# Two fused transformer blocks on one core: the small block inverses move from VectorE to GpSimd, and the work around them is reordered

## The chip, the core and the metric

The kernel runs on one core of a Trainium2 chip, in fp32 throughout. The metric is the time of one execution on the device in microseconds; the time of a kernel is the median of its runs. The engines are called as in the profile: PE (TensorE), DVE (VectorE), ACT (ScalarE), POOL (GpSimd) and SP (SyncE, which here only issues DMAs, in the order of its queue).

## The reference, cut to what matters

A sequence of 528 tokens of width 1024 goes through a gated delta net layer (GDN), a latent attention layer, and then a second block (gated linear attention, differential attention and a SwiGLU, all modulated by a condition vector). The change lies in the GDN and in one product of the second block:

```python
def gdn_mixer(...):            # 8 query/key heads, 16 value heads, causal convolution of width 4
    ...                        # in chunks: the delta rule needs, for each chunk and value head,
                               # the inverse of (1 + strictly triangular matrix of decayed k.k products)
def adaln_params(cond, w_mod, b_mod):
    return jnp.split(jax.nn.silu(cond) @ w_mod + b_mod, 6, axis=-1)
```

`w_mod` is 1024 x 6144. This product has nothing to do with the GDN; it is cut into 24 pieces of 256 columns and done beside it.

## The kernel before, in words

The GDN runs in eight passes (0 to 7), one for each pair of value heads that shares a query/key head. A chunk is 88 tokens (six chunks), so each pass has `MATS` = 12 triangular matrices of 88 x 88. A pass has two halves:

- `invert(i)` inverts the 12 matrices: first their diagonal blocks of 16 x 16, then, with PE products, blocks of 32 (the products of L2948 and L2956), 64 and 88.
- `scan(i)` goes through the six chunks in order, with short chains from PE to DVE and back.

Between these, PE does what the orders `beside(i, l, part)` and `scan_side(i)` say: the projections of the next pass in steps of one k (the dense items q, k, v, z, L2808), transposes of v and k (`natural`, L2834), the mean rows of the last pass (`ms`) and the modulation products of the condition vector, three items a pass: m0, m1, m2 (`modulate`, L2857). All three use weight slot 3, so the load of the next one (`mod_weights`, L2644, 1 MB) can be issued only when PE is done with the one before (`used`).

The diagonal blocks take a way through HBM. DVE makes the matrix (`pair_decays`, `pair_betas`), SP writes its diagonal blocks out in six DMAs (L2662) and reads them back as 72 partitions of one block each (L2665). DVE's `block_inverses` then does 28 small chained steps on 72 partitions and 14 to 56 elements (L3498 and L3500), SP writes the result out (`inverses_out`, L2669) and reads it back in six DMAs (`inverses_in`, L2676), and `start_inverse` (L3508, L3509) makes the two operands of L2948 of it.

All DMAs of this part stand in one queue, SP's, and a wait in it holds up everything behind: in `inverses_out(i)` SP waits for DVE's last block step, and behind it stand the load for m1, `inverses_in`, the mean rows and the load for m2. The weight loads of the next pass (`qk_weights`, `v_weights`, `z_weights`) are in the same queue. The other engines' queues are just as strictly in order, and ACT takes PE's items out of PSUM in the order in which PE makes them.

Before pass 0 the gate rows (`grow`) are written to HBM in six DMAs and are read back for each pass; the first pair matrix goes out behind them.

Of the kernel before, what the change touches and what calls it, by code (L numbers as in the profile page):

```python
# [13 lines left out]
ALU = mybir.AluOpType  # L14
# [15 lines left out]
QK_HEADS, V_HEADS = 8, 16  # L30
# [116 lines left out]
for _name, _n in (("pre0", 8), ("pre1", 8), ("post0", 8), ("post1", 8), ("kvn", 8), ("n1g", 8), ("n2g", 8),  # L147
# [20 lines left out]
 "gde": ("invP", 24), "kdd_d": ("invT", 80), "fo0": ("nd_in", 128), "fo1": ("nu_out", 128), "fi_mm": ("egb_d", 8), "fi0": ("nu_in", 768), "fi1": ("sv_d", 8), "snap_d": ("conv", 32),  # L168
# [33 lines left out]
def two_blocks(nc, t):  # L202

    ctx = ExitStack()
    with ctx:
# [147 lines left out]
        def beside(i, l, part):  # L353
            nxt = i + 1 < QK_HEADS
            def q(name, a, b):
                if nxt:
                    return [(name, i + 1, a, b)]
                row = {"qa": ("w0a", 0), "qb": ("w0a", 6), "ka": ("w0b", 0), "kb": ("w0b", 6)}[name]
                return [(row[0], i, row[1] + 3 * a // 4, row[1] + 3 * b // 4)]
            v0 = lambda h, a, b: [("v0" + h, i + 1, a, b)] if nxt else [("z0" + h, i, a, b)]  # L360
            own = lambda name: [(name, i, 0, 1)]
            out = lambda name: [(name, i - 1, 0, 1)] if i > 0 else []
            return {(1, 0): q("qa", 0, 4) + own("v0na"), (1, 1): q("qa", 4, 8) + out("ms") + own("m0") + own("v0nb"),
                    (2, 0): q("qb", 0, 4) + own("v1na"), (2, 1): q("qb", 4, 8) + own("v1nb"),
                    (3, 0): q("ka", 0, 4) + own("m1"), (3, 1): q("ka", 4, 8) + (own("mt") if i == FOLDS[0] else []),
                    (4, 0): q("kb", 0, 4) + own("kna"), (4, 1): q("kb", 4, 8) + own("knb"),
                    (5, 0): v0("a", 0, 4), (5, 1): v0("a", 4, 8), (6, 0): own("m2") + v0("b", 0, 4),
                    (6, 1): v0("b", 4, 8)}[l, part]
# [54 lines left out]
        def bounded_no(n):  # L423
# [11 lines left out]
            sg_d nd_in nu_out fo_mm xo_d out_st sq0_sum csil_z rev rr km_d h_in sqs_d""".split()  # L435
# [3 lines left out]
        def up(name, n):  # L439

            return s[name], n + REUSED.get(name, (None, 0))[1] + (name in CREDITED)
# [2182 lines left out]
        def _(sp):  # L2624
# [33 lines left out]
            def pairs_out(n):  # L2658
                sp.wait_ge(*up("nprep", n + 1))
                for q in range(NB16):  # L2660
                    x, w = blocks(q)
                    sp.dma_start(pair16[:, x, 0:w].rearrange("m j i -> j m i"),  # L2662
                                 NT[x].rearrange("p (m n) -> p m n", m=MATS)[:, :, x]).then_inc(s["nd_out"], 16)
                sp.wait_ge(*up("nd_out", 16 + 16 * NB16 * (n + 1)))
                sp.dma_start(W16, pair16.rearrange("m (q j) i -> (m q) (j i)", q=NB16)).then_inc(s["nd_in"], 16)  # L2665
# [5 lines left out]
            def inverses_in(n):  # L2671
# [17 lines left out]
            used("v1b", 0)  # L2689
            v_weights(1)  # L2690
            sp.wait_ge(*up("csil_z", 2))
            sp.dma_start(pair16.rearrange("m r i -> (m r i)").rearrange("(p n) -> p n", p=NB16 * B16), Kc[:, 0:MATS * B16])\
                .then_inc(s["nd_out"], 16)
            sp.wait_ge(*up("act_g", 8))
# [3 lines left out]
            sp.wait_ge(*up("nd_out", 16))  # L2698
            pairs_out(0)
            for i in range(QK_HEADS):  # L2700
# [4 lines left out]
                inverses_out(i)  # L2705
                used("m0", i)
                mod_weights(i, 1)
                inverses_in(i)
# [21 lines left out]
                if i + 1 < QK_HEADS:  # L2730
                    pairs_out(i + 1)
                    used("z1b", i)
                    z_weights(i + 1)
# [351 lines left out]
        def _(act):  # L3085
# [164 lines left out]
            def invert(i):  # L3250
# [3 lines left out]
                natural("v0na", i)  # L3254
                if nxt:
                    raw("qa", n)
                if i > 0:
                    mean_rows(i - 1)
                mod_row("m0", i)
# [7 lines left out]
                mod_row("m1", i)  # L3267
                if nxt:
                    decays(n)
                    raw("ka", n)  # L3270
                if i == FOLDS[0]:
                    mod_cols(i)
# [56 lines left out]
            pair_decay(0)  # L3329
# [5 lines left out]
            square(0)  # L3335
            raw("v0a", 0)
# [20 lines left out]
            b2_act(act)  # L3357


        @block.vector  # L3360
        def _(dve):
# [129 lines left out]
            def block_inverses(n):  # L3491

                dve.wait_ge(*up("nd_in", 16 * (n + 1)))
                w = W16.rearrange("p (j i) -> p j i", i=B16)
                for k in range(B16 - 2, 0, -1):
                    x, y, size = slice(0, k), slice(k + 1, B16), B16 - 1 - k
                    o = outer[:, 0:k * size].rearrange("p (j i) -> p j i", i=size)
                    dve_link(V.tensor_tensor(o, w[:, x, k:k + 1].broadcast_to([MATS * NB16, k, size]),  # L3498
                                             w[:, k:k + 1, y].broadcast_to([MATS * NB16, k, size]), ALU.mult))
                    ins = V.tensor_tensor(w[:, x, y], w[:, x, y], o, ALU.subtract)  # L3500
                    if k > 1:
                        dve_link(ins)
                ins.then_inc(s["sv_d"], 1)

# [47 lines left out]
            def invert(i):  # L3552
# [3 lines left out]
                if i > 0:  # L3556
                    block_inverses(i)
# [6 lines left out]
                if i == 0:  # L3564
                    block_inverses(i)
# [93 lines left out]
            convolve(0, 0)  # L3659
            for name in ("g0a", "g0b", "g1a", "g1b"):  # L3660
                exponent(name, 0)
            bounded(0)
            convolve(1, 0)
# [64 lines left out]
```

## Time and profile before

| | |
|---|---|
| median of 3 runs | 2043.51 us (2036.27 to 2043.71) |
| the profiled execution | 2040.18 us |
| its span | 2038.4 us |
| granted PE clock, mean | 0.993 |
| PE busy | 1984.3 us, 97% |
| DVE busy | 1055.9 us, 52% |
| ACT busy | 618.0 us, 30% |
| POOL busy | 0.2 us |

The span is that of the profiled execution from its first to its last instruction. Busy time is summed over the whole span; the GDN with its eight passes is the first 650 us of it. "Idle before" in a timeline row is the time for which that engine had nothing to do ahead of this instruction, with the engine or DMA that ended the wait. Of one fp32 matmul the profile shows two instructions.

### The profile page before, as it was taken

To read this page: it belongs to the slowest core of one execution; us is meant where nothing else is said; L and a number is where in the kernel's file an instruction comes from. 1 tells how busy PE (TensorE), PEld (TensorE's weight loads), DVE (VectorE), ACT (ScalarE), POOL (GpSimd) and SP (SyncE) were. 2 spreads that over 40 slices of the span, in tenths; PEclk is the share of its full clock that TensorE was granted. 3 is DMA by queue.
4 is the path that set the end of the run, shared out by engine and by line. 5 is a ranking of instruction groups with operands and counts; after the bars stand their busy time and mean duration, and the time that the engine had idled before them with its cause. 6 is when DMAs were issued, how large, how long until landed. Compare 5 with 4: busy or idle time off the path is not lost.

```text
span 2038.4 us, 30646 instructions
## 1 busy us (share of the span) xinstructions
PE 1984.3 (97%) x12760; PEld 1519.2 (75%) x12760; DVE 1055.9 (52%) x2283; ACT 618.0 (30%) x1263; POOL 0.2 (0%) x4
## 2 busy tenths in 40 slices
PE   8799999999999999999999999999999999999999
PEld 6587787778778886767765575765775688888888
DVE  4565665666663135665563146643477464566522
ACT  4243333333422224444443134322355210000000
POOL 0000000000000000000000000000000000000000
PEclk9899999999999999999999999999999999999999
DMA  5324333333352521111212322110101133333140
GB/s 172 102 84 131 111 110 106 109 117 101 94 145 59 150 78 32 36 34 34 68 41 63 85 87 63 44 43 21 42 21 42 42 93 109 90 96 83 58 134 21
DMA packets 219332, 160.62 MB, mean 79 GB/s; under 512 B 34211, under 2 KB 213307, under 8 KB 218939
## 3 DMA queue, kind: packets, MB, share of 16 engines
q1 hardware_dynamic: 219195, 158.67, 26.7%
q8 instruction: 101, 1.65, 0.3%
q14 instruction: 36, 0.29, 0.0%
HBM read 155.28 MB, written 3.37 MB: 78 GB/s over the span
## 4 chain that ended last, share of the span: by engine, by line
PE 87%; DVE 6%; DMA 4%; ACT 1%; issue 1%; SPq 0%; DVEq 0%; ACTq 0%
PE PS L2808 14%; PE PS L2043 13%; PE PS L2053 7%; PE PS L932 5%; PE PS L1793 4%; PE PS L872 4%; PE PS L1795 3%; PE PS L495 3%; DMA ring<-in_w_mod 3%; PE PS L1798 3%; PE PS L1968 3%; PE PS L472 2%; PE PS L1001 2%; PE PS L914 2%; PE PS L915 2%; PE PS L3017 1%
## 5 line engine op out<-in xcount | busy, mean ns | idle before, releaser
L2808 PE MATMUL PS<-hn_all,ring 128*128 128x264 f32 x1536 | 394.1, 393 | 0.0
L2808 PEld LDWEIGHTS PS<-hn_all,ring 128*128 128x128 f32 x1536 | 280.0, 191 | 49.0 <-issue 7.4
L932 PE MATMUL PS<-big,ring 128*128 128x256 f32 (+1 forms) x384 | 111.8, 450 | 0.0
L932 PEld LDWEIGHTS PS<-big,ring 128*128 128x128 f32 x384 | 72.6, 190 | 36.0 <-issue 29.3
L3414 DVE SCALAR_TENSOR_TENSOR scr<-scr,vecs 128x528 f32<-128x528 f32 x96 | 73.5, 766 | 29.2 <-ACT scr L3141 26.9
L1793 PE MATMUL PS<-ring,hn_all 128*128 128x256 f32 x384 | 88.0, 382 | 0.0
L2043 PE MATMUL PS<-scr 128*128 128x256 f32 x352 | 83.8, 380 | 1.0 <-DVE scr L2530 0.9
L2043 PE MATMUL PS<-hn_all,scr 128*128 128x256 f32 x352 | 83.3, 379 | 0.4 <-DVE hn_all L2538 0.4
L1793 PEld LDWEIGHTS PS<-ring,hn_all 128*128 128x128 f32 x384 | 71.3, 190 | 10.7 <-issue 0.8
L2043 PEld LDWEIGHTS PS<-scr 128*128 128x128 f32 x352 | 66.6, 190 | 11.0 <-DVE scr L2530 2.1
L2043 PEld LDWEIGHTS PS<-hn_all,scr 128*128 128x128 f32 x352 | 66.8, 190 | 9.9 <-DVE hn_all L2538 0.8
L2275 ACT ACTIVATE scr<-scr 128x512 f32<-128x512 f32 x22 | 13.9, 630 | 192.9 <-DVE scr L2558 192.9
L1795 PE MATMUL PS<-hn_all,ring 128*128 128x512 f32 x160 | 72.2, 597 | 0.0
L1244 DVE TENSOR_TENSOR PS<-PS,CT 128x128 f32<-128x128 f32 x64 | 19.2, 300 | 97.5 <-PE PS L915 95.4
L3247 ACT ACTIVATE scr<-PS 128x176 f32<-128x176 f32 x48 | 15.3, 318 | 175.3 <-PE PS L3036 175.3
L1076 ACT ACTIVATE scr<-PS,scr 128x528 f32<-128x528 f32 (+1 forms) x64 | 34.6, 540 | 82.6 <-DVE scr L1246 82.6
L1968 PE MATMUL PS<-big,ring 128*128 128x256 f32 (+1 forms) x192 | 56.2, 451 | 2.4 <-DMA ring<-in_w_out 2.4
L2600 DVE TENSOR_TENSOR scr<-PS,scr 128x256 f32<-128x256 f32 x28 | 11.5, 423 | 88.6 <-PE PS L2053 88.6
L495 PE MATMUL PS<-big,ring 128*128 128x264 f32 x256 | 57.3, 386 | 0.0
L1798 PE MATMUL PS<-hn_all,ring 128*128 128x384 f32 x160 | 54.1, 489 | 1.1 <-DVE scr L2387 1.1
L495 PEld LDWEIGHTS PS<-big,ring 128*128 128x128 f32 x256 | 48.6, 190 | 8.3
L3140 ACT ACTIVATE scr<-PS,vecs 128x264 f32<-128x264 f32 x64 | 30.7, 479 | 79.0 <-PE PS L2808 79.0
(510 smaller groups left out, 3719.6 us busy)
## 6 DMA issues: line engine op xcount, KB each, us to landing
ring<-in_w_mod SPq DMA_DIRECT2D x24, 1024.0 KB, 7.3
ring<-in_gdn_w_in SPq DMA_DIRECT2D x16, 1024.0 KB, 5.8
ring<-in_w_in SPq DMA_DIRECT2D x12, 1024.0 KB, 5.4
hn_all<-in_w_ffn_in SPq DMA_DIRECT2D x22, 512.0 KB
ring<-in_w_ffn_in SPq DMA_DIRECT2D x22, 512.0 KB, 5.3
ring<-in_gdn_w_in SPq DMA_DIRECT2D x16, 512.0 KB, 5.3
ring<-in_gdn_w_out SPq DMA_DIRECT2D x8, 1024.0 KB, 6.7
ring<-in_mla_w_in SPq DMA_DIRECT2D x8, 1024.0 KB, 5.3
```

What stands on the lines that cost most here:

```text
L472: ins = nc.tensor.matmul(PS[:, b + h, 0:x.stop - x.start], wslot(m % 4, P, 16)[:, k, :], src[:, k, x], start=(k == first), stop=(k == 15))
L495: ins = nc.tensor.matmul(PS[:, b, 0:HALF], wslot(m % 4, P, 16)[:, k, :], src[:, k, banks[h]], start=(k == 0), stop=(k == 15))
L872: ins = mm(PS[:, b_, 256 * x:256 * x + 256], w[:, k, :], y[:, k, :], start=(k == 0), stop=(k == 3))
L932: ins = mm(PS[:, MOUT[j % 2], x], wslot(m % 4, P, 16)[:, k, :], oq[:, k, x], start=(k == 0), stop=(k == 15))
L1793: ins = mm(PS[:, b, 0:256], xm[:, k, m * P:(m + 1) * P], w[:, k, :], **f)
L1795: ins = mm(PS[:, b, :], w[:, k, m * P:(m + 1) * P], xm[:, k, CTX:TOK2], **f)
L1798: ins = mm(PS[:, b + h, 0:TOK2 // 2], w[:, k, m * P:(m + 1) * P], xm[:, k, h * TOK2 // 2:(h + 1) * TOK2 // 2], **f)
L1968: ins = mm(PS[:, MBANK[m % 4], x], wslot(1 + sl % 2, 256)[:, k, (m % 2) * P:(m % 2 + 1) * P], mix[:, k, x], start=(k == (4 if m < 4 else 0 ...
L2043: ins = mm(f_bank(u, q), a[:, k, :], b[:, k, :], start=(k == 0), stop=(k == 3))
L2053: ins = mm(PS[:, q, 0:QTR], a[:, k, :], b[:, k, :], start=(k == 0), stop=(k == KH - 1))
L2808: ins = mm(o, wslot(slot_, 256)[:, k, m * P:(m + 1) * P], hn[:, k, b * HALF:(b + 1) * HALF], start=(k == 0), stop=(k == KD - 1))
L3414: ins = V.scalar_tensor_tensor(out=acc[c % 2], in0=pre[c % 2][:, j:j + L], scalar=CONV[:, j, tile:tile + 1], in1=acc[c % 2], op0=ALU.mult, ...
```

## The change

In `beside`, m0 moves one place forward (in front of the second half of the q item and of the mean rows `ms`), m1 one place back (behind the second half of the k item); ACT's order follows. In SP's queue the load for m1 now stands in front of `inverses_out` and not behind it. For the first pass the block writes of the pair matrix (`pairs_write`) stand in front of the load of v and the gate rows, while the read (`pairs_read`) still stands behind them. At the start DVE does the second convolution ahead of the exponents, and ACT the exponential of the pair decays behind the squares. `block_inverses` becomes GpSimd's only work, in a queue of its own, with the same 28 steps, each chained to the one before by a semaphore.

The parts of the diff, in order: `beside`; SP's queue; ACT in `invert(i)` and at the start; GpSimd; DVE in `invert(i)` and at the start.

```diff
-            return {(1, 0): q("qa", 0, 4) + own("v0na"), (1, 1): q("qa", 4, 8) + out("ms") + own("m0") + own("v0nb"),
+            return {(1, 0): q("qa", 0, 4) + own("v0na") + own("m0"), (1, 1): q("qa", 4, 8) + out("ms") + own("v0nb"),
                     (2, 0): q("qb", 0, 4) + own("v1na"), (2, 1): q("qb", 4, 8) + own("v1nb"),
-                    (3, 0): q("ka", 0, 4) + own("m1"), (3, 1): q("ka", 4, 8) + (own("mt") if i == FOLDS[0] else []),
+                    (3, 0): q("ka", 0, 4), (3, 1): q("ka", 4, 8) + own("m1") + (own("mt") if i == FOLDS[0] else []),
...
             used("kb", 0)
             qk_weights(1)
-            used("v1b", 0)
-            v_weights(1)
             sp.wait_ge(*up("csil_z", 2))
             sp.dma_start(pair16..., Kc[:, 0:MATS * B16]).then_inc(s["nd_out"], 16)
+            sp.wait_ge(*up("nd_out", 16))
+            pairs_write(0)
+            used("v1b", 0)
+            v_weights(1)
             sp.wait_ge(*up("act_g", 8))
             for c in range(NCH):
                 sp.dma_start(grow[:, c * C:(c + 1) * C], ...).then_inc(s["grow_out"], 16)
             sp.wait_ge(*up("grow_out", 16 * NCH))
-            sp.wait_ge(*up("nd_out", 16))
-            pairs_out(0)
+            pairs_read(0)
             for i in range(QK_HEADS):
                 ...
-                inverses_out(i)
                 used("m0", i)
                 mod_weights(i, 1)
+                inverses_out(i)
                 inverses_in(i)
...
                 natural("v0na", i)
+                mod_row("m0", i)
                 if nxt:
                     raw("qa", n)
                 if i > 0:
                     mean_rows(i - 1)
-                mod_row("m0", i)
...
-                mod_row("m1", i)
                 if nxt:
                     decays(n)
                     raw("ka", n)
+                mod_row("m1", i)
...
-            pair_decay(0)
...
             silu(0, 0)
             silu(1, 0)
             square(0)
+            pair_decay(0)
             raw("v0a", 0)
...
+        @block.gpsimd
+        def _(gp):
+            gp_link = Chain(gp, s["gp_chain"]).link
+            G = nc.gpsimd
+            def block_inverses(n):
+                gp.wait_ge(*up("nd_in", 16 * (n + 1)))
+                w = W16.rearrange("p (j i) -> p j i", i=B16)
+                for k in range(B16 - 2, 0, -1):
+                    x, y, size = slice(0, k), slice(k + 1, B16), B16 - 1 - k
+                    o = outer[:, 0:k * size].rearrange("p (j i) -> p j i", i=size)
+                    gp_link(G.tensor_tensor(o, w[:, x, k:k + 1].broadcast_to([MATS * NB16, k, size]),
+                                             w[:, k:k + 1, y].broadcast_to([MATS * NB16, k, size]), ALU.mult))
+                    ins = G.tensor_tensor(w[:, x, y], w[:, x, y], o, ALU.subtract)
+                    if k > 1:
+                        gp_link(ins)
+                ins.then_inc(s["sv_d"], 1)
+            for i in range(QK_HEADS):
+                block_inverses(i)
...
-                if i > 0:
-                    block_inverses(i)
                 attention_decays(i)
                 output_decays(i, 0)
                 output_decays(i, 1)
                 if nxt:
                     dve.wait_ge(*up("attn_d", i + 1))
                     chunk_gates(n)
-                if i == 0:
-                    block_inverses(i)
                 mod_part(i, 0)
...
             convolve(0, 0)
+            convolve(1, 0)
             for name in ("g0a", "g0b", "g1a", "g1b"):
                 exponent(name, 0)
             bounded(0)
-            convolve(1, 0)
```

## Rows read from the trace of the kernel before

**Rows 1.** The page: busy us (share of the span) and instructions of each engine

```profile
PE 1984.3 (97%) x12760; PEld 1519.2 (75%) x12760; DVE 1055.9 (52%) x2283; ACT 618.0 (30%) x1263; POOL 0.2 (0%) x4
```

**Rows 2.** The waits of PE: us in total, times, longest

```profile
PE PS L2857 <- DMA ring<-in_w_mod: 21.0, 8, 12.8
```

**Rows 3.** Timeline of pass 0: SP, PE, DVE (start, us, what, idle before)

```profile
66.39 2.63 SPq L2662 DMA_DIRECT2D pair_blocks<-scr  x6
70.12 0.30 SPq L2665 DMA_DIRECT2D scr<-pair_blocks  x1
...
78.94 0.39 SPq L2644 DMA_DIRECT2D ring<-in_w_mod  x1
...
84.61 1.93 PE L2857 MATMUL PS<-ring,csil 128*32 128x256 f32 x16 [12.85 <-DMA ring<-in_w_mod]
...
89.52 0.66 PE L2948 MATMUL PS<-scr 32*32 32x32 f32 x45
...
72.11 0.17 DVE L3498 TENSOR_TENSOR scr<-scr 72x14 f32<-72x14 f32 x1 [5.99 <-DMA scr<-pair_blocks]
...
85.61 0.56 DVE L3508 TENSOR_TENSOR scr<-CT,scr 88x384 f32<-88x384 f32 x1 [3.59 <-DMA scr<-inverse_blocks]
```

**Rows 4.** Timeline of pass 1: SP, PE, DVE

```profile
137.42 0.30 SPq L2665 DMA_DIRECT2D scr<-pair_blocks  x1
...
150.85 0.40 SPq L2669 DMA_DIRECT2D inverse_blocks<-scr  x1
151.39 0.38 SPq L2644 DMA_DIRECT2D ring<-in_w_mod  x1
...
160.26 1.91 PE L2857 MATMUL PS<-ring,csil 128*32 128x256 f32 x16 [2.47 <-DMA ring<-in_w_mod]
...
164.88 0.94 PE L2948 MATMUL PS<-scr 32*32 32x32 f32 x72
...
138.82 2.36 DVE L3414 SCALAR_TENSOR_TENSOR scr<-scr,vecs 128x528 f32<-128x528 f32 x3
...
142.80 0.16 DVE L3498 TENSOR_TENSOR scr<-scr 72x14 f32<-72x14 f32 x1
...
149.18 1.25 DVE L3529 TENSOR_TENSOR scr<-scr 88x1056 f32<-88x1056 f32 x1
...
150.54 1.33 DVE L3521 TENSOR_TENSOR scr<-scr,res 128x528 f32<-128x528 f32 x2
...
161.35 0.55 DVE L3508 TENSOR_TENSOR scr<-CT,scr 88x384 f32<-88x384 f32 x1 [1.85 <-DMA scr<-inverse_blocks]
```

**Rows 5.** Timeline of pass 7: SP, PE, DVE

```profile
578.98 0.30 SPq L2665 DMA_DIRECT2D scr<-pair_blocks  x1
...
600.40 0.78 PE L2948 MATMUL PS<-scr 32*32 32x32 f32 x56
...
598.92 0.56 DVE L3508 TENSOR_TENSOR scr<-CT,scr 88x384 f32<-88x384 f32 x1 [5.00 <-DMA scr<-inverse_blocks]
```

**Rows 6.** A window of pass 1: busy us of five engines, granted clock, DMA share, GB/s

```profile
160.20:165.00 4.80, 4.74 (x34) 2.90 (x36) 1.13 (x2) 1.37 (x3) 0.00 (x0) 0.64 0.58 200
```

**Rows 7.** Timeline of pass 2: SP, PE

```profile
212.77 0.30 SPq L2665 DMA_DIRECT2D scr<-pair_blocks  x1
...
234.26 1.07 PE L2857 MATMUL PS<-ring,csil 128*32 128x256 f32 x16 [1.11 <-DMA ring<-in_w_mod]
...
237.24 0.95 PE L2948 MATMUL PS<-scr 32*32 32x32 f32 x72
```

**Rows 8.** Timeline of the start: ACT, PE

```profile
43.60 1.28 ACT L3332 ACT_TABLE_LOAD   x1
...
47.44 1.16 PE L2878 MATMUL PS<-scr,CT 128*128 128x264 f32 x4 [1.26 <-ACT scr L3151]
```

**Rows 9.** GpSimd's timeline; SP's line L2662 (ns min/median/max)

```profile
0.27 0.10 POOL L3694 MEMSET const-float32-1.0<- 128x1 f32 x1
...
L2662 SPq DMA_DIRECT2D pair_blocks<-scr x48: 303/438/760, 66.4 to 577.5; - x48
```

More of the change, by code:

```diff
@@ L167 @@
     "osq": ("dmin_d", 26), "oss_d": ("qk_d", 8), "dmerge": ("nprep", 8), "gabs": ("attn_d", 8),
- "gde": ("invP", 24), "kdd_d": ("invT", 80), "fo0": ("nd_in", 128), "fo1": ("nu_out", 128), "fi_mm": ("egb_d", 8), "fi0": ("nu_in", 768), "fi1": ("sv_d", 8), "snap_d": ("conv", 32),
+ "gde": ("invP", 24), "kdd_d": ("invT", 80), "fo0": ("nd_in", 128), "fo1": ("nu_out", 128), "fi_mm": ("egb_d", 8), "fi0": ("nu_in", 768), "fi1": ("sv_d", 8), "fo_mm": ("gp_chain", 216), "snap_d": ("conv", 32),
     "mo0": ("go0", 32), "mo1": ("go1", 32), "mo2": ("go2", 32), "mo3": ("go3", 32), "mout": ("gout", 12),
@@ L434, in two_blocks @@
             gpair gmask gattn mix_d wo_in0 wo_in1 wo_mm x1_d sq3_d ms3 rs3_d mt3_d xm2_d nu_in sv_d egb_d hid_d
-            sg_d nd_in nu_out fo_mm xo_d out_st sq0_sum csil_z rev rr km_d h_in sqs_d""".split()
+            sg_d nd_in nu_out gp_chain xo_d out_st sq0_sum csil_z rev rr km_d h_in sqs_d""".split()
         s = {n: sem(n) for n in names}
@@ L2656, in blocks, with pairs_write @@
                 return slice(B16 * q, B16 * q + w), w
-            def pairs_out(n):
+            def pairs_write(n):
                 sp.wait_ge(*up("nprep", n + 1))
@@ L2663, in pairs_out, with pairs_read @@
                                  NT[x].rearrange("p (m n) -> p m n", m=MATS)[:, :, x]).then_inc(s["nd_out"], 16)
+            def pairs_read(n):
                 sp.wait_ge(*up("nd_out", 16 + 16 * NB16 * (n + 1)))
@@ L2730, in _ @@
                 if i + 1 < QK_HEADS:
-                    pairs_out(i + 1)
+                    pairs_write(i + 1)
+                    pairs_read(i + 1)
                     used("z1b", i)
@@ L3489, in _ @@
             c12 = lambda ap: ap.rearrange("p (m n) -> p m n", n=B32)
[L3491 to L3503, printed above, removed]
             def start_inverse(n):
```

## The prediction

> **What bounds the kernel now.** I read the page first: PE is busy for 97% of the span, DVE for 52%, POOL for practically nothing [rows 1]. So a gain has to come out of PE's idle time, and work taken from DVE is worth nothing unless PE waits for it. Next the waits of PE: the longest by far is L2857, the modulation products, which wait for the load of their own weights eight times, 21.0 us in all, 12.8 of them at once [rows 2]. Then the timeline of the first two passes. In pass 0 the products m1 wait 12.85 us [rows 3]: SP issues their load only at 78.94, because in its queue it stands behind the write of the inverses, and that behind DVE's 28 block steps. In pass 1 the load is issued at 151.39, the products start 8.9 us later, and PE has been idle for 2.47 us [rows 4]. That leaves 5.7 us of the 21.0 for passes 2 to 7, 0.95 each; pass 2 has 1.11 [rows 7].
>
> An idle stretch also lowers the granted clock: behind the 2.47 us the next 4.8 us show 0.64 [rows 6], so a part of them ran at 1.2 and not at 2.4 GHz. From the start of m1 to L2948 it is 4.6 us there [rows 4] and 3.0 in pass 2, behind an idle stretch of 1.11 [rows 7]: 1.6 us more.
>
> Behind m1 the next thing is L2948, which needs the 16x16 inverses. I count from the SP issue L2665 (the read of the pair blocks) to L2948. Before it is 27.5 us in pass 1 [rows 4], 24.5 in pass 2, which stands for passes 2 to 6 [rows 7], and 21.4 in pass 7 [rows 5]. Without the m1 stall PE would be there at 23.4 (27.5 less 2.47 and 1.6), 23.5 (24.5 less 0.95) and 20.5 us. That is the time that the new chain of inverses has.
>
> **The change part by part.**
>
> *Modulation items and loads.* m0 moves ahead of four k-steps and the mean rows, m1 behind four k-steps, some 2 us each way. In pass 1 m1 was wanted at 157.8 (160.26 less 2.47) and now is at some 159.8; its load, now ahead of the wait for the inverses and behind an m0 that ends about 2 us sooner, issues near 149.3 and, even at 8.9 us, lands at 158.2. In pass 0 it issues behind the gate row read, at about 69.9 and not 78.94, lands 5.7 us later as before (75.6), wanted at 71.8 + 2.0 = 73.8. So the stalls of m1 go, but for 2 us in pass 0. m2 then comes 2 us sooner behind m1, but it is the last of the three and four product groups away, and its load follows m1's end at once: covered, even at 8.9 us. The load's issue in front of the inverses' write costs SP 0.4 us. Behind SP's wait for the inverses stand their read-back, the mean rows and the third load; all are late if the inverses are, and L2948 with them, so m2 keeps its distance.
>
> *First pair matrix ahead of the gate rows.* The six pair writes, 2.6 us of issue, now run in the place of the six gate row writes, and these behind them. But the pair read still waits for the gate rows to land, which they did by 66.39 and now do some 2.8 us later, 69.2. The read issues at 69.5 and not at 70.12 [rows 3]: 0.6 us, where six writes seemed to come off.
>
> *Start.* With the second convolution ahead of the exponents, the squares are ready 2.2 us earlier and PE's wait of 1.26 us at L2878 goes. But the exponential of the pair decays now stands behind Silu work and in front of the logarithm that the second L2878 waits for: one more table load of 1.28 us [rows 8]. The gain moves one item on and is lost. I take 0; the other end is that load saved, -1.3 us.
>
> *Block inverses by GpSimd.* DVE's 28 steps run from 142.80 to 149.18, 0.23 us each [rows 4]. DVE starts them only when its scan work is done; GpSimd may start at 137.42 + 2.0 (the read's landing: 70.12 to 72.11 [rows 3]), 3.4 us sooner. Against that stands whatever a step costs more. The trace holds no arithmetic on GpSimd at all, only memsets of 0.10 us [rows 9]. Lower end: DVE's step, 0.23. Upper end: 0.67, the costliest step in the same stretch with both operands in SBUF (L3521, two in 1.33 [rows 4]). The steps are chained by semaphores and small, 14 to 56 elements a partition, so fixed costs decide; the one row of small work that a sequencer does in many instructions of its own is SP's issue, 0.44 us [rows 9]. I take 0.42, nearest to that: 28 x 0.42 = 11.8 us.
>
> The Trainium skill, GPSIMD Engine Reference, section "Elementwise — side-by-side cycle accounting", speaks against the move: two-input work costs 2.6 cycles an element there against DVE's one, about twice the time over all. By that the step would be 0.46 (an estimate) and the sum 9 us above the forecast's; by DVE's row alone it would be the fast rival's.
>
> Both engines now work on SBUF at once. From 139.4 to 152 DVE has 1.8 us of L3414, 1.25 of L3529 and 1.33 of L3521 with both inputs in SBUF, 4.4 us [rows 4]. What GpSimd loses by it no row shows: 0 to 4.4 us. I take 2.8 (2.0 in pass 0, where 3.1 us of such work lie there). The other way, DVE may be late in L3414, which stands in the scan in front of steps that PE waits for: 0 to 0.4 us a pass, I take 0.2, 1.4 in all.
>
> *The sum.* From the inverses' write to L3508 it took 10.5 us in pass 1 (150.85 to 161.35), with two loads in flight [rows 4], and 7.0 in pass 0 (6.7 from the load issued 0.3 behind the write) [rows 3]; I take 7.5, ends 6.4 and 10.5. L3508 to L2948 is 1.5 us [rows 5]. The chain: 2.0 + 11.8 + 2.8 + 7.5 + 1.5 = 25.6 us. Against before: pass 1 -1.9, passes 2 to 6 +1.1 each, pass 7 +4.2. Pass 0: 69.5 + 2.0 + 11.8 + 2.0 + 7.0 + 1.5 = 93.8 for L2948, where it was 89.52 [rows 3]: +4.3. Together +12.1. Half clock behind the waits of pass 7 (1.6) and, in part, pass 1 (0.8); with DVE's 1.4 it makes +15.9 us. The profiled execution took 2040.2 us, 3.3 below the median of the runs: 2056 by the one, 2059 by the other. I forecast 2058, slower by 0.7%. DVE's relief of 6.4 us a pass is taken at nothing: no product waits for L3529 and L3521, which come earlier, and in the next thing, the convolution, DVE waits for ACT and PE.
>
> **The rivals.**
>
> *Fast: the GpSimd step is DVE's.* Step 0.23, nothing lost between the engines. The chain is 17.4 us and hidden in passes 1 to 7: -4.1 - 5.7 = -9.8; pass 0 ends at 86.4, -3.1. That is 2031 us. For it: the work is tiny. Against: nothing but memsets is shown. Under a step of about 0.27 it is faster by over 0.5%. Chance 0.15.
>
> *Even: step 0.33.* Chain 23.0: hidden in passes 1 to 6 (-8.9), +1.6 in pass 7, +1.7 in pass 0, +1.4 for DVE: -4.2, 2039 us. Half of the m1 stall is given back at both ends. Chance 0.25.
>
> *Lock: the two engines exclude each other.* GpSimd loses all 4.4 us: 1.6 us more in seven passes, 1.1 in pass 0: 2071 us, a little more if the middle passes fall to half clock. Against it: no row has both at work. Chance 0.10. The Trainium skill, SBUF — State Buffer, section "Who interferes with whom", has that rule: a DVE instruction with two SBUF inputs and a GpSimd instruction that reads SBUF block one another; no run of before shows it.
>
> *Far: GpSimd becomes the bound.* Step 0.57: 28 steps are 16.0 us, 3.5 lost, a return of 8, chain 31.0: +3.5, 5 x 6.5, +9.6, pass 0 +9.5, together 55.1; half clock in seven passes 11.2, DVE 1.4: +68, 2111 us. At 0.67 and 4.4 lost it is 2141. Chance 0.25.
>
> **How the numbers follow.** Base 0.25 (steps 0.36 to 0.5), fast 0.15, even 0.25, lock 0.10, far 0.25. About 0.5%, 10 us, is what can be told from no change here. Faster: 0.15. Within 0.5%: the even case and a third of the base, 0.33. Slower: 0.52. The likeliest case alone reaches from 2045 to 2075. The range must take in parts of both ends: 2030 to 2115.
>
> **What would show it.** POOL with 224 instructions more, and their start-to-start spacing: 0.42, and 0.27 and 0.57 as the borders. The waits of PE: L2857 under 3 us in all, L2948 (its weight load) now behind DVE L3509, some 2 us in passes 1 to 6, 5 in pass 7, and 16 in pass 0. L2644 issued ahead of L2669 in each pass. L3529 right behind the scan. The prediction is wrong if POOL's spacing is outside 0.33 to 0.5, if the return takes under 6.4 or over 10.5 us, or if DVE's steps in the scan grow by more than 0.2 us a pass.

## The result and the profile after

The changed kernel takes 2047.01 us (median of 20 runs, 2044.32 to 2051.28), the one before 2040.90 (20 runs, 2036.27 to 2043.71): 1.0034 of before, 95% interval [1.0027, 1.0041]. So it is slower by 0.34%, 6.1 us between the medians and 6.9 by the ratio, where the forecast said 0.7%, 15 us. The profiled execution took 2044.32 us and is the shortest of the 20; its span is 2042.5, 4.1 more than before. The rows below are of this execution and can account for these 4.1 us only.

The page's line of the engines and the waits of PE, of the changed kernel:

```profile
PE 1987.2 (97%) x12760; PEld 1520.6 (74%) x12760; DVE 1015.3 (50%) x2059; ACT 619.3 (30%) x1264; POOL 82.4 (4%) x228
```

```profile
PE PS L2952 <- DVE scr L3522: 17.7, 8, 9.7
PE PS L2861 <- DMA ring<-in_w_mod: 3.8, 1, 3.8
PE PS L2960 <- issue: 2.7, 1, 2.7
```

The 21.0 us in which m1 waited for its weights [rows 2] have become 3.8, all in pass 0. In their place stand 17.7 us of waiting for the 16x16 inverses, which PE met without a wait before (L2952 was L2948): 9.7 of them in pass 0, 8.0 in passes 1 to 7. Together the two waits are 0.5 us more than before. The waits that the profile puts down to "issue", that is to no semaphore and no transfer, are 5.0 us in all and were 3.5, and PE is busy for 2.9 us more at a clock that is lower behind the waits; other waits are 0.8 us less. That makes the 4.1 us.

Pass 0 of the changed kernel, SP, PE and DVE (start, us, what, idle before); the rows that answer to [rows 3]:

```profile
69.51 0.30 SPq L2667 DMA_DIRECT2D scr<-pair_blocks  x1
...
70.25 0.42 SPq L2644 DMA_DIRECT2D ring<-in_w_mod  x1
82.12 0.31 SPq L2671 DMA_DIRECT2D inverse_blocks<-scr  x1
83.76 2.63 SPq L2678 DMA_DIRECT2D scr<-inverse_blocks  x6
...
77.38 1.94 PE L2861 MATMUL PS<-ring,csil 128*32 128x256 f32 x16 [3.77 <-DMA ring<-in_w_mod]
88.97 1.49 PE L2952 MATMUL PS<-scr 32*32 32x32 f32 x72 [9.66 <-DVE scr L3522]
...
87.75 0.56 DVE L3521 TENSOR_TENSOR scr<-CT,scr 88x384 f32<-88x384 f32 x1 [12.73 <-DMA scr<-inverse_blocks]
```

L2952 starts at 88.97, 0.55 us ahead of before's L2948 [rows 3]. The long wait has only been split and moved: m1 no longer waits 12.85 us but 3.77, and L2952 waits 9.66. Behind it TensorE is at its lower level for a while: the granted clock is 0.51 from 88.97 to 92.97, and 0.61 in the longer window of pass 0 shown here, which takes in the wait (columns as in [rows 6]):

```profile
82.00:96.00 14.00, 7.03 (x160) 5.91 (x161) 2.72 (x5) 0.49 (x1) 0.09 (x1) 0.61 0.31 86
```

Pass 1 of the changed kernel, against [rows 4]: SP, PE, GpSimd, DVE.

```profile
138.33 0.30 SPq L2667 DMA_DIRECT2D scr<-pair_blocks  x1
...
150.38 0.38 SPq L2644 DMA_DIRECT2D ring<-in_w_mod  x1
153.10 0.31 SPq L2671 DMA_DIRECT2D inverse_blocks<-scr  x1
157.31 2.63 SPq L2678 DMA_DIRECT2D scr<-inverse_blocks  x6
...
161.06 1.07 PE L2861 MATMUL PS<-ring,csil 128*32 128x256 f32 x16
162.40 0.95 PE L2952 MATMUL PS<-scr 32*32 32x32 f32 x72 [0.27 <-DVE scr L3522]
...
145.75 0.30 POOL L3376 TENSOR_TENSOR scr<-scr 72x56 f32<-72x56 f32 x1
146.12 0.30 POOL L3378 TENSOR_TENSOR scr<-scr 72x56 f32<-72x56 f32 x1
146.50 1.30 POOL L3376 TENSOR_TENSOR scr<-scr 72x56 f32<-72x56 f32 x1
147.88 0.86 POOL L3378 TENSOR_TENSOR scr<-scr 72x56 f32<-72x56 f32 x1
148.81 0.63 POOL L3376 TENSOR_TENSOR scr<-scr 72x54 f32<-72x54 f32 x1
...
140.04 2.36 DVE L3441 SCALAR_TENSOR_TENSOR scr<-scr,vecs 128x528 f32<-128x528 f32 x3
...
146.40 1.26 DVE L3542 TENSOR_TENSOR scr<-scr 88x1056 f32<-88x1056 f32 x1 [2.29 <-PE PS L3040]
...
147.86 1.44 DVE L3534 TENSOR_TENSOR scr<-scr,res 128x528 f32<-128x528 f32 x2
```

Three things are to be seen. GpSimd's largest steps start 0.37 us apart where nothing holds them, 0.30 of it work; over all eight passes the unhindered steps start 0.29 to 0.38 us apart, 0.35 in the median. While a DVE instruction with two SBUF inputs is at work (L3542, L3534) one GpSimd step ends and no more, and takes about as long as it: 1.30 beside L3542, 0.86 and 0.63 beside the two of L3534. And the inverses' write (L2671), issued 2.7 us behind the 1 MB load of m1 (L2644), lets the read-back go only 4.21 us later; in pass 0, where the load was long in, that took 1.64.

How far the start of L2952 lies behind that of before's L2948, pass by pass: -0.55, -2.48, -3.14, -2.52, -1.64, -0.34, +0.24, +2.39 us. From the read of the pair blocks to L2952 pass 1 is 3.4 us shorter than before (the stall of [rows 4]), but 1.5 of them were lost between L2952 of pass 0 and that read; passes 3 to 6 give the gain back in small pieces, pass 7 gives 2.5 at once from read to L2952, and 1.7 come behind it.

At the start the exponential of the pair decays has its own table load. ACT and PE of the changed kernel, against [rows 8]:

```profile
45.02 1.28 ACT L3181 ACT_TABLE_LOAD   x1
...
45.95 1.05 PE L2882 MATMUL PS<-scr,CT 128*128 128x264 f32 x4
...
50.11 1.16 PE L2882 MATMUL PS<-scr,CT 128*128 128x264 f32 x4 [1.32 <-ACT scr L3186]
```

The first L2882 no longer waits, the second now does, for 1.32 us.

### The profile page after: what moved, and what is told of

It is laid out like the page before. It is cut to its first block, busy times and chain, and to the rows that moved or that the text cites. A ratio compares the mean times of both kernels' runs of the same rounds, so it can differ in the third digit from the quotient of the medians.

```text
span 2042.5 us, 30650 instructions
## 1 busy us (share of the span) xinstructions
PE 1987.2 (97%) x12760; PEld 1520.6 (74%) x12760; DVE 1015.3 (50%) x2059; ACT 619.3 (30%) x1264; POOL 82.4 (4%) x228
## 4 chain that ended last, share of the span: by engine, by line
PE 81%; DVE 5%; DMA 4%; POOL 4%; issue 2%; SPq 2%; ACT 2%; DVEq 0%; POOLq 0%; ACTq 0%
PE PS L2043 13%; PE PS L2812 10%; PE PS L2053 7%; PE PS L932 5%; PE PS L1793 4%; PE PS L872 4%; PE PS L1795 3%; PE PS L495 3%; PE PS L1968 3%; PE PS L1798 3%; POOL scr L3376 2%; POOL scr L3378 2%; PE PS L472 2%; PE PS L1001 2%; PE PS L914 2%
## 5 line engine op out<-in xcount | busy, mean ns | idle before, releaser
L932 PEld LDWEIGHTS PS<-big,ring 128*128 128x128 f32 x384 | 72.7, 190 | 36.0 <-issue 29.3
L3441 DVE SCALAR_TENSOR_TENSOR scr<-scr,vecs 128x528 f32<-128x528 f32 x96 | 73.6, 766 | 49.8 <-ACT scr L3145 47.5
L1793 PEld LDWEIGHTS PS<-ring,hn_all 128*128 128x128 f32 x384 | 71.3, 190 | 10.7 <-issue 0.8
L3376 POOL TENSOR_TENSOR scr<-scr 72x14 f32<-72x14 f32 (+6 forms) x112 | 44.1, 394 | 502.2 <-DMA scr<-pair_blocks 494.0
```

The costliest lines, as they stand in the source:

```text
L932: ins = mm(PS[:, MOUT[j % 2], x], wslot(m % 4, P, 16)[:, k, :], oq[:, k, x], start=(k == 0), stop=(k == 15))
L1793: ins = mm(PS[:, b, 0:256], xm[:, k, m * P:(m + 1) * P], w[:, k, :], **f)
L3376: gp_link(G.tensor_tensor(o, w[:, x, k:k + 1].broadcast_to([MATS * NB16, k, size]), w[:, k:k + 1, y].broadcast_to([MATS * NB16, k, size]), ...
L3441: ins = V.scalar_tensor_tensor(out=acc[c % 2], in0=pre[c % 2][:, j:j + L], scalar=CONV[:, j, tile:tile + 1], in1=acc[c % 2], op0=ALU.mult, ...
```

## The experiments

Twelve kernels. Ratios are to the kernel before, run on the same chip at the same time (its medians there were 2038.27 to 2039.86 us). "Landing" is the time from the issue of the inverses' write to that of their read-back, which waits for the write to land; "return", as in the prediction, goes on to DVE's use of them (L3521), so where DVE comes to L3521 without a wait it measures DVE and not the transfer.

**e1: all of the change but GpSimd.** The block inverses go back to DVE, to the places they had before.

```diff
-        @block.gpsimd
-                block_inverses(i)
...
+                if i > 0:
+                    block_inverses(i)
                 attention_decays(i)
...
+                if i == 0:
+                    block_inverses(i)
                 mod_part(i, 0)
```

> The changed kernel with the block inverses back on DVE, at their old places. My theory: the reordering is worth time and GpSimd gives it back. DVE's 28 steps start later but end near 150.3 in pass 1, 2.8 us before GpSimd's 153.1, and in pass 0 near 77.9 and not 82.1. So PE's wait at L2952 (17.7 us in all, 9.7 of it in pass 0) falls to some 6 us, and with less half clock the time is 7 us below the kernel before (ratio 0.9965) and some 13 below the changed one. The rival, that the reordering only moves the wait and GpSimd costs nothing, expects the time of the changed kernel, ratio 1.003.

2059.53 us, 1.0099 [1.0084, 1.0114]. The theory that GpSimd gives back what the order gains fell: without GpSimd the order is worse still. SP in pass 1 and PE of this kernel:

```profile
149.29 0.35 SPq L2706 DMA_DIRECT2D scr<-gate_rows  x1
149.68 0.43 SPq L2644 DMA_DIRECT2D ring<-in_w_mod  x1
150.16 0.55 SPq L2671 DMA_DIRECT2D inverse_blocks<-scr  x1
157.90 2.64 SPq L2678 DMA_DIRECT2D scr<-inverse_blocks  x6
...
163.04 1.49 PE L2952 MATMUL PS<-scr 32*32 32x32 f32 x72 [3.29 <-DVE scr L3513]
```

DVE is done with the inverses at 148.1, but the write stands in SP's queue behind the gate rows, which wait for `attention_decays`, which stands behind the inverses on DVE; and behind the load. It goes at 150.16, 0.48 us behind the load, and its landing takes 7.74 us. In passes 1 to 7 it is 5.3 to 7.7, the return 9.2 to 12.7, PE waits 1.8 to 4.4 us in each (26.4 in all with pass 0), and behind most of these waits the granted clock is low:

```profile
163.00:168.00 5.00, 4.96 (x80) 4.08 (x81) 0.56 (x1) 0.00 (x0) 0.00 (x0) 0.50 0.96 266
```

**e2: GpSimd alone.** The kernel before, its queues and orders untouched, with `block_inverses` on GpSimd (the other half of e1's diff).

> The kernel before with the block inverses on GpSimd and nothing else changed. In the old order of SP the load for m1 stands behind the inverses, so every microsecond that they are late makes m1 late too. My theory: +4.3 us in pass 0 and about 2 us in each of the other seven passes, +18 us, ratio 1.009. The rival, that GpSimd costs nothing because it starts sooner than DVE could, expects 1.000.

2042.31 us, 1.0016 [1.0004, 1.0028]. GpSimd costs nearly nothing. Its write goes later, but in passes 1 to 6 the landing takes 1.7 to 2.4 us, where before's took 3.4 to 3.9. Two large transfers are issued ahead of the write: the load of z (pass 2: at 222.27, the write at 228.15) and the read of the gate rows (528 KB), which waits for `attention_decays`. Since DVE does this sooner now, the gate rows go 5.4 us ahead of the write and not 0.39 as before. Which of the two made the difference e10 tells. m1 waits 1.1 us or less in passes 1 to 6, its load issued behind the write.

**e3: the load behind the inverses.** The changed kernel with one pair of lines put back.

```diff
+                inverses_out(i)
                 used("m0", i)
                 mod_weights(i, 1)
-                inverses_out(i)
                 inverses_in(i)
```

> The changed kernel with one line moved back: in SP's queue the load for m1 stands behind the write of the inverses again; the items keep their new places. From the inverses' write to the first read-back it took 4.2 us with the load in flight and 1.6 in pass 0 where it had landed. Theory: the return gets 2 us shorter in passes 1 to 7, which takes most of PE's 8.0 us at L2952 there, but the load issues 2.7 us later and lands near 160.5 for an m1 wanted at 161.1, and in pass 0 it issues at 82.5 and not 70.3, so m1 and then L2952 end later there: within 3 us of the changed kernel. The rival, that the load ahead is the part that pays, expects the m1 waits back and 5 us or more slower than the changed kernel.

2034.22 us, 0.9975 [0.9965, 0.9985]: faster than before, and 0.6% faster than the changed kernel. Pass 2 of e3, SP:

```profile
228.34 0.31 SPq L2671 DMA_DIRECT2D inverse_blocks<-scr  x1
228.69 0.38 SPq L2644 DMA_DIRECT2D ring<-in_w_mod  x1
230.10 2.63 SPq L2678 DMA_DIRECT2D scr<-inverse_blocks  x6
```

and the waits of PE:

```profile
PE PS L2861 <- DMA ring<-in_w_mod: 16.4, 2, 15.1
...
PE PS L2952 <- DVE scr L3522: 2.3, 3, 1.3
```

The landing takes 1.8 us and not 4.2. Not all of that is won: the read-back now runs beside the load, and where DVE waits for it (passes 0, 1 and 7) it takes 5.5, 6.8 and 4.5 us to L3521, where it took 4.0, 3.9 and 3.9. The return is 7.4 to 8.6 us in passes 1 to 7 of e3 and 8.0 to 9.2 in the changed kernel; in passes 2 to 6 of e3 DVE comes to L3521 without a wait, the transfers are in before it, so the 7.4 to 7.9 us there are DVE's. In passes 1 to 7 PE waits 3.4 us at L2952 and m1 together (2.3 less 0.2 in pass 0, and 1.3 of m1 in pass 7) where the changed kernel waits 8.0; in pass 0 it is 15.4 against 13.4, since there the load ahead was a gain. The span is 8.1 us shorter than after's: 2.8 by these waits, some 3.6 by the "issue" waits below, the rest by PE's busy time, 1.6 less. So only 2.8 us of the gain are traced to the load's place; that the "issue" waits went because of it is not shown. Between the medians it is 12 to 13 us; the rest of that stands in no trace.

**e4: two steps of 28.** The changed kernel with the last two GpSimd steps only; the inversion of the diagonal blocks is left out but for them. It tells whether GpSimd's time is on the path at all.

```diff
-                for k in range(B16 - 2, 0, -1):
+                for k in (1,):
```

> The changed kernel with only the last 2 of the 28 GpSimd steps; the other 26 are left out, so the blocks are not inverted. It shows what the new order is worth when the steps cost nothing. Theory: the wait at L2952 is gone but for 2 us in pass 0, the half clock behind it too: 20 us below the changed kernel, 14 below the kernel before (ratio 0.993). A rival, that the changed kernel's time is lost elsewhere (DVE slowed in the scan, the start), expects less than half of that.

2041.91 us, 1.0013 [1.0003, 1.0024]. 26 steps a pass, some 12 us of GpSimd, are worth 0.2%. SP in pass 2:

```profile
218.39 0.38 SPq L2644 DMA_DIRECT2D ring<-in_w_mod  x1
218.81 0.55 SPq L2671 DMA_DIRECT2D inverse_blocks<-scr  x1
226.05 2.63 SPq L2678 DMA_DIRECT2D scr<-inverse_blocks  x6
```

In pass 2 the write goes 12.2 us behind the read and not 14.5, because SP's queue holds it behind the gate rows, m0 and the load; then it is 0.42 us behind the load and lands in 7.2 us, with a return of 11.1. Nearly all that the faster inverses win is lost again there: in passes 1 to 6 read to L2952 is 24.4 to 25.4 us with 2 steps, 23.8 to 25.7 with 28, and in pass 7 22.9 against 23.9. In pass 0 L2952 starts 5.2 us sooner.

**e5 and e6: does DVE lock GpSimd out?** The changed kernel with `attention_decays` twice more (two SBUF inputs), or with two memsets of the same tile (no input) in front of it. They were made for their traces.

```diff
+                for _ in range(2):
+                    dve_link(V.tensor_tensor(h2(AT), h2(DT), rep(kqm), ALU.mult))      # e5
+                    dve_link(V.memset(AT, 0.0))                                        # e6
                 V.tensor_tensor(h2(AT), h2(DT), rep(kqm), ALU.mult).then_inc(s["attn_d"], 1)
```

> The changed kernel with the DVE instruction of the attention decays done three times (two more of 1.25 us, both inputs in SBUF) while GpSimd is at its steps. Theory of the lock: GpSimd stands still for each, its 28 steps take about 2.5 us more than 12.8 in pass 1, with two more steps of 0.9 to 1.3 us. Rival, that DVE only slows it a little: under 0.5 us more.

> The changed kernel with two memsets of the same 88x1056 tile ahead of the attention decays: DVE is as busy (two more of 0.94 us) but reads nothing. Lock through the second read path: GpSimd's 28 steps stay at 12.8 us in pass 1, its steps beside the memsets at 0.3. If any DVE work on SBUF stops it: 1.9 us more.

GpSimd's steps in pass 1 of e5, beside DVE's three instructions of 1.27 us each (one of the kernel, two added):

```profile
146.18 1.29 POOL L3376 TENSOR_TENSOR scr<-scr 72x56 f32<-72x56 f32 x1
147.55 1.22 POOL L3378 TENSOR_TENSOR scr<-scr 72x56 f32<-72x56 f32 x1
148.85 1.19 POOL L3376 TENSOR_TENSOR scr<-scr 72x54 f32<-72x54 f32 x1
```

Each instruction added holds one more step, for about its own length: the 28 steps take 14.7 us and not 12.8. Beside the memsets of e6 (0.94 us each) no step is longer than 0.3 us, and the 28 take 12.5. By the Trainium skill, SBUF — State Buffer, section "Who interferes with whom", DVE's second pair of ports is GpSimd's only one and is held exclusively; the traces agree, 1.2 to 1.3 us a step against 0.3. The times were 2045.89 and 2050.07 us, one run each, which tells nothing about the time at this size.

**e7: the first read at once.** e1 with the pair read of pass 0 directly behind the pair writes, and the exponential of the pair decays back behind `norm_exp`.

```diff
             pairs_write(0)
+            pairs_read(0)
...
             sp.wait_ge(*up("grow_out", 16 * NCH))
-            pairs_read(0)
...
-            pair_decay(0)
             raw("v0a", 0)
...
             norm_exp(0)
+            pair_decay(0)
```

> DVE inverses and the new order, and two things more: the first pair read stands directly behind the pair writes, ahead of the load of v and the gate rows, and the first pair decays' exponential comes behind the norm's, where its table is loaded already. Theory: the read issues near 64 and not 69.5, so PE's wait at L2952 of pass 0 falls by some 5 us, and the wait of 1.3 us at the second L2882 goes: 5 to 7 us below the kernel with DVE inverses, 13 below the kernel before (ratio 0.994). Rival, that the first pass is then held by the load for m1: no more than 2 us.

2059.78 us, 1.0102 [1.0084, 1.0121]: nothing gained on e1, though the read goes at 62.28. The inverses' write of pass 0 then runs into the load of m1, issued 1.42 us ahead, and lands in 5.85 us and not 2.64 as in e1; m1 waits 5.1 us. The expectation of 0.994 fell together with e1's.

**e8: e3 and another order in pass 0.** Gate rows first, pair writes, read, load of m1, then v; the inverses of pass 0 on DVE, those of passes 1 to 7 on GpSimd. The exponential of the pair decays stands behind `norm_exp`, as in e7.

```diff
+            (six gate row writes)
             pairs_write(0)
+            pairs_read(0)
+            used("m0", 0)
+            mod_weights(0, 1)
             used("v1b", 0)
             v_weights(1)
...
                 inverses_out(i)
+                if i > 0:
+                    used("m0", i)
+                    mod_weights(i, 1)
```

> The changed kernel with the load for m1 behind the write of the inverses in passes 1 to 7, and a new order for pass 0: gate rows first (they are ready sooner than the pair matrix), then the pair writes and their read, then the load for m1, then that of v; DVE does the inverses of pass 0, GpSimd the others; the first pair decays' exponential stands behind the norm's. Theory: the read issues near 65 and not 69.5, the inverses are there 4 us sooner for DVE's shorter steps, no 1 MB load stands ahead of their write, and the m1 wait of 15.1 us in pass 0 goes. L2952 of pass 0 near 80 and not 91: 11 us less than with the load behind alone, and 1.3 us at the start: ratio to the kernel before 0.992. Rival, that what is gained in pass 0 is lost to half clock or to the load of v: at most 4 us less, 0.9955.

2023.02 us, 0.9918 [0.9904, 0.9932]: with e10 the fastest of all. Pass 0 of e8, SP and PE:

```profile
62.97 0.30 SPq L2667 DMA_DIRECT2D scr<-pair_blocks  x1
63.31 0.40 SPq L2644 DMA_DIRECT2D ring<-in_w_mod  x1
...
71.41 0.33 SPq L2671 DMA_DIRECT2D inverse_blocks<-scr  x1
74.37 2.63 SPq L2678 DMA_DIRECT2D scr<-inverse_blocks  x6
...
79.55 1.49 PE L2955 MATMUL PS<-scr 32*32 32x32 f32 x72 [6.25 <-DVE scr L3540]
```

The load now has 8.1 us ahead of the write. The first inverse product (here L2955) starts at 79.55, 9.4 us ahead of the changed kernel's, and m1 does not wait.

**e9: e3 with DVE's inverses**, to price GpSimd where the load is not in the way.

> The load for m1 behind the write of the inverses, items further apart, and all block inverses on DVE: against the run with the same order and GpSimd it changes the engine alone. Theory: in passes 1 to 7 DVE is ready 1 to 2 us sooner, but its write then falls into the load of z and takes 3.5 and not 1.8 us to land, so L2952 comes at the same time; in pass 0 it is 4 us sooner: 3 us below the same order with GpSimd, ratio to the kernel before 0.996. The rival, that DVE's relief is what pays, expects it slower than with GpSimd, 1.000 or more.

2030.42 us, 0.9950 [0.9938, 0.9962], against e3's 0.9975. So with the load behind the inverses GpSimd costs 4 to 5 us, most of it in pass 0, where DVE is free anyway: read to first inverse product is 16.91 us there and 21.27 in e3. In passes 1 to 6 the two agree (23.6 to 24.3 and 23.6 to 24.4), pass 7 is 21.3 against 23.3. The landing takes 3.3 to 4.6 us in passes 1 to 6, as expected; the reason expected, the load of z, does not hold, as e10 shows.

**e10: e9, the order of e8 in pass 0, and z later.** In passes 1 to 6 the load of z goes behind the third modulation load.

```diff
                 mod_weights(i, 2)
+                if 0 < i < QK_HEADS - 1:
+                    used("z1b", i - 1)
+                    z_weights(i)
```

> All inverses on DVE, the load for m1 behind their write, the new order of pass 0, and in passes 1 to 6 the load of z behind the last modulation load, where nothing small waits. Theory: the inverses' write finds no 1 MB load ahead of it and lands in 1.8 us in every pass; all the waits in passes 1 to 6 were small already, so it is within 2 us of the kernel with GpSimd in passes 1 to 7 and the same pass 0, ratio 0.991. Rival, that GpSimd is needed: 5 us slower than that.

2024.25 us, 0.9926 [0.9909, 0.9942], level with e8, as expected. The theory behind it fell: with the load of z gone the landing should have taken 1.8 us, and in passes 1 to 6 it takes 3.6 to 4.7, no less than in e9. SP in pass 2:

```profile
213.64 0.35 SPq L2708 DMA_DIRECT2D scr<-gate_rows  x1
214.04 0.39 SPq L2671 DMA_DIRECT2D inverse_blocks<-scr  x1
214.47 0.67 SPq L2644 DMA_DIRECT2D ring<-in_w_mod  x1
218.06 2.62 SPq L2678 DMA_DIRECT2D scr<-inverse_blocks  x6
```

What is left ahead of the write is the read of the gate rows, 528 KB issued 0.39 us before it in passes 1 to 6 of the kernel before, of e9 and of e10 alike; it is in 3.3 to 4.5 us behind the write's issue, within 0.7 us of the write itself. In e2, e3 and e8 it goes 5.4 us ahead and the landing is 1.7 to 2.5 us. No run moves the gate rows alone, so this is read from the traces and not tested. If it holds, it is what GpSimd gives: DVE, freed of the inverses, releases the gate rows early.

The profiled execution of e10 (2030.96 us, the longest of its six) has an "issue" wait of 3.5 us, on which more below.

**e11: the changed kernel with z later**, e10's edit alone.

> The changed kernel, its load for m1 still ahead of the inverses' write, with the load of z in passes 1 to 6 moved behind the third modulation load. Theory: small transfers land behind the large ones that were issued ahead of them. With one large load ahead and not two, the inverses' write lands in about 3 and not 4.2 to 5.3 us, PE's wait at L2952 in passes 1 to 6 (5.2 us) goes: 3 to 5 us below the changed kernel, ratio to the kernel before 1.001. Rival, that the return is a fixed cost of the way through HBM: as the changed kernel.

2033.81 us, 0.9967 [0.9954, 0.9980]. I had expected 3 to 5 us below the changed kernel and no gain on the one before; it is some 13 us below the changed kernel. The landing takes 2.3 to 3.9 us, 3.27 in pass 2 with the load 2.73 ahead: without the load of z in flight as well 0.9 to 2.4 us of it go in passes 1 to 6, and there L2952 waits no more. Those waits are the 5 us expected; the spans differ by 9.0 us, 4.1 of it "issue" waits, which are gone here.

**e12: a queue of its own.** Is it the order in SP's queue that holds the write back, or the transfer itself? The write is issued by GpSimd.

```diff
-                inverses_out(i)                       # SP
...
                 block_inverses(i)                     # GpSimd
+                gp.wait_ge(*up("sv_d", i + 1))
+                gp.dma_start(inv16..., W16).then_inc(s["nu_out"], 16)
```

> The changed kernel, its load for m1 still ahead of the inverses, but the write of the inverses (72 partitions) issued by GpSimd in a queue of its own right behind its 28 steps, and not by SP. Theory of the queue's order: what delays the write in the changed kernel (1.64 us from issue to the issue of the read-back in pass 0, where nothing is ahead, and 4.1 to 5.3 in passes 1 to 7 with the load issued some 3 us ahead in the same queue) is that it stands behind the load in SP's queue. In a queue of its own it should be back 1.7 to 3 us after the last GpSimd step in every pass, even with the load in flight; the wait of PE for the first inverse product then falls under 0.5 us in passes 1 to 6 and the time comes to about 0.997 to 0.999 of before, as with the load behind the inverses (0.9975). Rival, bandwidth: all transfers share the same DMA engines, and the load takes them whoever issues: the write takes 4 us or more here too and the time stays at 1.003, or is a little over that for the cost of an issue on GpSimd.

2049.82 us, 1.0065 [1.0044, 1.0086]. Pass 1 of e12, GpSimd and SP:

```profile
152.57 0.38 SPq L2644 DMA_DIRECT2D ring<-in_w_mod  x1
160.80 2.63 SPq L2678 DMA_DIRECT2D scr<-inverse_blocks  x6
...
155.58 0.56 POOL L3385 DMA_DIRECT2D inverse_blocks<-scr  x1 [0.31 <-POOL scr L3377]
```

The theory of SP's order fell, and the time rose. From the end of GpSimd's last step to the issue of the read-back it is 5.5 us in pass 1 (4.24 in the changed kernel) and 2.44 in pass 0 (1.67): the load delays the write by 3.1 us in its own queue and by 2.6 in SP's. The two share whatever carries them; a queue does not separate them, and an issue by GpSimd costs 0.8 us more. This is what the Trainium skill says, DMA: Bandwidth & Descriptors, section "Issuing engines are not separate DMA queues": DMAs of all issuers run on the same 16 engines and interleave. What it is that they share, and which part of it delays the write, is not shown.

## Why the prediction was right in sign and wrong in size

The steps that failed are terms of the sum: the GpSimd step, pass 0 and the half clock were charged too dear, the return too cheap, and the errors cancelled only in part. In the sum they are +12.1 us up to L2948 of pass 7, where the trace has +2.4.

**The return, taken at 7.5 us and as untouched by the order: too short.** From the write to DVE's L3521 the changed kernel takes 8.0 to 9.2 us in passes 1 to 7, 1.0 more than charged on average. I charged the load in front of the inverses' write 0.4 us, its issue on SP. Its price is in the landing, as the traces show together:

| the last 1 MB load, against the write | landing, us | return, us |
|---|---|---|
| none within 11 us (after, pass 0) | 1.6 | 5.6 |
| 0.35 behind (e3, passes 1 to 7) | 1.8 to 3.3 | 7.4 to 8.6 |
| 0.4 to 1.0 behind, gate rows 0.39 ahead (before, e9, e10, passes 1 to 6) | 3.3 to 4.7 | 8.3 to 10.6 |
| 2.7 ahead (e11, passes 1 to 5) | 2.7 to 3.3 | 7.9 |
| 2.7 ahead, and z (after, passes 1 to 5) | 4.2 to 5.3 | 8.1 to 9.1 |
| 1.56 ahead (e1, pass 2) | 5.3 | 9.2 |
| 0.42 to 0.57 ahead (e1, passes 1 and 3 to 7; e4, passes 1 to 7) | 5.7 to 7.7 | 9.5 to 12.7 |

From the load's issue to the end of the landing it is 5.4 to 8.2 us in all rows with a load ahead: the write lands about when the load does. A return of 7.9 us is DVE's own time in e11 and in most passes of e3. The 10.5 us of [rows 4], read as those of two loads in flight, were taken with the gate rows issued between them. The worst place for the load is just ahead of the write; just behind it slows the read-back, and 12 us ahead it costs nothing. In the changed kernel GpSimd's own slowness puts 2.7 to 3.2 us between the two, so the price there is moderate, PE's waits of 0.3 to 2.8 us a pass against 0 to 1.3 in e3. e3, which takes it out, turns the sign, 1.0034 to 0.9975, though not by these waits alone. With DVE's faster inverses the same order meets the worst place (e1), which is why the reordering without GpSimd is the slowest of all.

**The GpSimd step, taken at 0.42 us: too dear.** Unhindered it is 0.29 to 0.38 start to start, 0.21 to 0.30 of it work for 14 to 56 elements; the 28 steps took 12.8 us in pass 1 and I had 14.6 (11.8 + 2.8). This is the term that made the sum too large: 1.8 us in each of seven passes, and 3.1 in pass 0 (10.7 against 13.8). The estimate by the Trainium skill's page (GPSIMD Engine Reference, section "Elementwise — side-by-side cycle accounting"), 0.46, was further off: against DVE's 0.20 to 0.25 these steps take some 1.5 times as long and not twice. I took the row of SP's issue for lack of a nearer one; it was not one.

**The lock, 2.8 us a pass out of 0 to 4.4: a little too cheap.** The six blocked steps of pass 1 lose 3.4 us against steps of the same size. As a mechanism the lock rival was true, and e5 and e6 show it; its price was lower than the rival's 4.4, since one step gets through in each DVE instruction. The other way DVE loses nothing in the scan: L3441 takes 2.36 us x3 as before [rows 4], where I had charged 1.4 us in all. Elsewhere it loses a little: the second instruction of L3534 takes 0.76 to 0.82 us in the eight kernels with GpSimd's 28 steps and 0.70 in the others.

**Chain against need.** I had the chain at 25.6 us and the need at 23.4 to 23.5. Measured: 23.8 to 25.7 from the read to L2952 in passes 1 to 7, and, less PE's wait, a need of 23.5 to 23.9 in passes 1 to 6 and 21.1 in pass 7 (20.5 forecast). So the waits at L2952 are 0.3 to 1.8 us in passes 1 to 6 (2 predicted) and 2.8 in pass 7 (5 predicted). A cheaper step and a dearer return half cancelled: the chain was 1 us shorter than forecast on average, not 1.8.

**Pass 0, +4.3: wrong, it is -0.55 us.** L2952 starts at 88.97 and not at 93.8: 3.1 us by the steps, 1.4 by the return (5.6 and not 7.0: before, the load stood 0.3 us behind the write; now it is in long before), 0.3 by the last part. m1 waits 3.8 us there and not 2, because its load takes 7.1 us and not 5.7. Half clock behind the wait of 9.66 us costs 1.5 us, which I had not charged in pass 0.

**Half clock in passes 1 and 7, 2.4 us: not there.** In the changed kernel the granted clock is 1.00 in the 4 us behind the waits of 0.27 us in pass 1, 1.84 in pass 6 and 2.81 in pass 7. The length of the wait just ahead does not decide alone: in e1 the clock fell behind waits of 1.8 and 2.4 us and not behind one of 2.0.

**Right:** the read of pass 0 at 69.51 (69.5 forecast), the gain at the start that moves one item on (1.32 us for 1.26), and the end of the m1 stalls in passes 1 to 7. The rivals Fast and Far are ruled out by the spacing, and Even (0.33) had nearly the right step but not its time: it left the return as it was. That the time still lies in the stated range is partly the luck of errors that cancel.

**What stays open.** In pass 4 PE has a wait that no semaphore ended, at L2960 in the changed kernel (2.7 us) and at the same product in the kernel before (2.3), e2 (2.5), e4 (2.9), e5 (2.5), e6 (3.1), e12 (3.1) and, shorter, e1 (1.1); in e10 it is L2967, 3.5 us. It is absent in e11 and under 1 us in e3, e7, e8 and e9. Behind it PE is at its lower level. The windows of pass 4 in the changed kernel:

```profile
384.00:388.00 4.00, 1.30 (x73) 1.11 (x74) 0.12 (x1) 0.49 (x1) 0.00 (x0) 0.81 0.66 223
388.00:392.00 4.00, 4.00 (x11) 2.89 (x11) 2.71 (x7) 0.30 (x1) 0.00 (x0) 0.50 0.02 6
```

It comes and goes with small shifts in time, and in the profiled executions its absence is 2 to 3 us of the gain of e3, e8 and e11 on the kernel before, and about 4 on the changed one. The traces hold one clue: a 16 KB packet of the queue that the page lists as "instruction" (q8). In the changed kernel it starts at 384.97, inside the wait, and is in at 386.02; PE goes on at 387.54. In each of the thirteen traces that have the wait, long or short, PE goes on 1.2 to 1.6 us after this packet is in, and where the packet is in early enough (e3: 383.57) there is next to no wait. That PE waits there for its own next instructions is the likely reading, but not shown; what makes the packet late is open, and no experiment was made on it.

## What to carry to other kernels

A small transfer on the path costs what is in flight beside it (here 1.6 to 7.9 us for the same 72 KB): before putting a large load in front of it, ask when that load will have landed, and put it at least its own landing time ahead or directly behind. Look at every large transfer ahead of it, and not only at the one that you moved. When two changes are bundled, time them apart; here the part that looked dangerous (GpSimd) was nearly free (e2, +0.16%), and the one that looked free, the load's place, cost the gain. A step whose result has slack may go to a slow engine, but not in the pass where the fast engine is idle.

## What the runs showed of the hardware

- Small chained fp32 steps of GpSimd (72 partitions, 14 to 56 elements, each waiting for the one before) start 0.29 to 0.38 us apart, DVE's 0.20 to 0.25.
- During a DVE instruction with two SBUF inputs GpSimd completes one such step and no more; a DVE memset does not touch it. DVE itself lost at most 0.13 us in an instruction.
- A write of 72 KB issued up to 3.5 us behind a 1 MB load landed 5.4 to 8.4 us behind the load's issue, about when the load did, from the same queue or from another.
- PE stood still for up to 3.5 us with no semaphore to wait for, and went on 1.2 to 1.6 us after a 16 KB packet of its core's "instruction" queue was in.
